# Order and waits of the pair phase in a two-branch decoder step: Gram matrices, the sample token's state steps, one table load

## The chip, the cores and the metric

The kernel runs on the 8 cores of one Trainium2 chip. Every core runs the same program on its own data and none waits for another. The metric is the device time of the slowest core in microseconds (us); a lower number is better. Each core has five engines with queues of their own: TensorE (PE, with its weight loads PEld), VectorE (DVE), ScalarE (ACT), GpSimd (POOL) and SyncE (SP, which issues DMAs here). They meet only at semaphores: an instruction can wait for a count, and its end can raise one.

## The reference, cut to what matters

One layer of a decoder with two parallel mixers, RWKV-7 time mixing and gated linear attention (GLA), then a gated feed-forward net. A prompt of 1024 tokens starts from empty state, and 8 sample tokens each continue a state of their own. The part that the change touches is the RWKV-7 recurrence, for each of 16 heads of width 64:

```python
def step(S, inp):
    r_t, w_t, k_t, v_t, kk_t, a_t = inp
    sa = jnp.einsum('bhvk,bhk->bhv', S, -kk_t)
    S = (S * w_t[:, :, None, :]
         + sa[..., None] * (kk_t * a_t)[:, :, None, :]
         + v_t[..., None] * k_t[:, :, None, :])
    o_t = jnp.einsum('bhvk,bhk->bhv', S, r_t)
    return S, o_t
...
kk = kk / jnp.maximum(jnp.sqrt(jnp.sum(kk * kk, axis=-1, keepdims=True)), 1e-12)
k = k.astype(f32) * (1.0 + (a - 1.0) * lp['k_a'].astype(f32))
```

The state S of a head is 64x64. The sample token needs one such step on a stored state.

## The kernel before, in words

A core owns the last 128 of its tokens (its prompt is shifted so that the owned tokens end it) and one sample token. It computes the recurrence over all 1024 tokens up to them, so no core needs another's state. The stages in order: norm of the input and its split into a high and a low part; four GLA heads (to about 320 us); eight head pairs of RWKV-7 (about 320 to 1014 us); output product and feed-forward net.

A head pair fills 128 partitions, 64 for each head, and the prompt is cut into 16 chunks of 64 tokens. A pair `i` has two phases:

- The first phase (`first_phase` on ACT and DVE, `projection` on PE) makes r, k, v, decay W, rate A and the norm N of the keys from the input. It is spread over 32 slots `s` (`SLOTS`). Into the same slots go the 16 state steps of the pair before: in each even slot `chunk_step` on PE multiplies the state by a chunk's map into bank 3, and `chunk_side` on DVE (L1449) makes the next state from it, which the next `chunk_step` waits for. `sample_step` does the sample token's state step of that pair: products in slot 2, three DVE operations in slot 7 (L1455, L1456, L1458), the read-out in slot 11.
- The second phase (`chunk_products` on PE, `second_phase` on ACT and DVE) makes the Gram matrices of update keys and queries for each chunk (`gram`, banks 3 and 4), masks them on DVE (`GL`, L1532), sends the result through DRAM so that the diagonal blocks lie as DVE wants them (`relay` on SP), inverts the blocks on DVE (`block_inverses`), sends them back the same way, and builds each chunk's map from them.

Which slot an operation has is worked out from PE costs by `slots()` and read from `ENDS`. With these costs the last W product is in slot 4, the last A in slot 9, the own tokens' r (R) in slot 11, N in slots 11, 12 and 14, V from slot 15 to after the last one. So DVE's decay sum (L1428, and the scan L1429) stands in slot 6, ACT's table load for Ln and Exp (L1017) in slot 10, the scaling of R (ACT) and its use (DVE L1415, L1417) in slot 12, K and AR0 and BE on DVE (L1433, L1438, L1443) in slots 24, 26 and 28.

The queues are strict: an instruction that waits holds all that stands behind it on its engine. PE's matmuls all show as L569, its transposes as L798, L808 and L831; most of ACT's work shows as L1021. Names: `AR0` are the queries kk times decay for all chunks, `AR1` the own queries r times decay for the two owned chunks, `BE` the update keys, `KE` the keys, `O` the pair's output, whose state part DVE adds (`add_state_part`, L1466) before it raises `o_ready`.

## Time and profile before

| | us |
|---|---|
| median of 3 runs | 1176.22 |
| lowest and highest | 1172.89, 1177.21 |
| profiled execution, its own time | 1183.18 |
| its span on the slowest core (core 7) | 1181.2 |
| spans of all 8 cores | 1168.7 to 1181.2 |
| PE busy in that span | 1044.0 (88%) |
| DVE, ACT, POOL busy | 467.8, 324.0, 141.7 |

```profile
PE   5699999999797898988998999989989947899996
PEclk9699898989899899999899998899899966788988
DMA  8140303030122013021111120230220172589451
```

The three lines cut the span into 40 slices of 29.5 us; a digit is a share in tenths. The first is PE's busy share, the second the share of full TensorE clock that was granted, the third the busy share of the DMA engines. The pair phase covers about slices 12 to 34.

### The profile page before, as it was taken

How to read it: one execution, taken by the hardware profiler on the slowest of the kernel's cores; microseconds unless marked ns; L12 is line 12 of the kernel's file. 1: busy time of each engine (PE TensorE's matmuls, PEld its weight loads, DVE VectorE, ACT ScalarE, POOL GpSimd, SP SyncE). 2: the span in 40 equal slices, each digit the busy share in tenths (PEclk: the TensorE clock that was granted, in tenths of full speed). 3: DMA queues.
4: the chain of work that ended last, by engine and by line, in shares of the span. 5: the costliest groups of instructions: out<-in, count | busy, mean ns of one | idle time of the engine just before them, and what ended most of it. 6: DMA issues, size and time to landing. Idle time of an engine off the chain costs nothing.

```text
span 1181.2 us, 27213 instructions; the slowest of 8 cores (1168.7 to 1181.2 us)
## 1 busy us (share of the span) xinstructions
PE 1044.0 (88%) x12400; PEld 913.6 (77%) x12400; DVE 467.8 (40%) x1044; ACT 324.0 (27%) x552; POOL 141.7 (12%) x84
## 2 busy tenths in 40 slices
PE   5699999999797898988998999989989947899996
PEld 3589696969677868878788688678787746799996
DVE  1631506060435455545454554544554542110001
ACT  4342414141343043232441430432323300210000
POOL 0000000000220122022121201210220200000000
PEclk9699898989899899999899998899899966788988
DMA  8140303030122013021111120230220172589451
GB/s 242 35 127 22 100 2 120 1 103 1 52 56 42 20 58 59 3 77 42 55 28 38 57 44 21 57 60 3 71 47 2 25 224 81 161 242 299 164 172 43
DMA packets 73619, 90.22 MB, mean 76 GB/s; under 512 B 54160, under 2 KB 56416, under 8 KB 71328
## 3 DMA queue, kind: packets, MB, share of 16 engines
q1 hardware_dynamic: 72416, 85.84, 25.8%
q0 software_dynamic: 1088, 2.64, 0.8%
q8 instruction: 98, 1.61, 0.6%
q14 instruction: 17, 0.14, 0.0%
HBM read 80.06 MB, written 8.40 MB: 75 GB/s over the span
## 4 chain that ended last, share of the span: by engine, by line
PE 74%; DVE 10%; ACT 6%; issue 6%; DMA 2%; SPq 1%; DVEq 0%; ACTq 0%
PE bank L569 72%; ACT phase L1021 3%; ACT L1017 1%; DVE phase L1429 1%; PE bank L831 1%; DVE x_low L1318 1%; DVE phase L1321 1%; ACT wv_high L1028 1%; DMA gram_relay<-phase 1%; DMA phase<-in_w_glo 1%; DMA phase<-gram_relay 1%; SPq L401 1%; DVE phase L1449 1%; PE bank L808 1%; DVE phase L1428 0%
## 5 line engine op out<-in xcount | busy, mean ns | idle before, releaser
L569 PE MATMUL bank<-phase 64*64 64x64 f32 (+3 forms) x4504 | 227.0, 237 | 44.7 <-DVE phase L1449 15.0
L569 PEld LDWEIGHTS bank<-phase 64*64 64x64 f32 (+3 forms) x4504 | 181.1, 143 | 102.1 <-issue 55.6
L569 PE MATMUL bank<-phase,kept 64*64 64x64 f32 (+2 forms) x2368 | 223.4, 272 | 13.8 <-ACT phase L1021 10.6
L569 PEld LDWEIGHTS bank<-phase,kept 64*64 64x64 f32 (+1 forms) x2368 | 192.6, 176 | 24.5 <-DMA kept<-in_consts 6.5
L569 PE MATMUL bank<-kept 128*128 128x129 f32 (+5 forms) x816 | 160.9, 333 | 13.0 <-ACT phase L1021 6.8
L569 PEld LDWEIGHTS bank<-kept 128*128 128x128 f32 (+3 forms) x816 | 109.7, 191 | 52.6 <-issue 26.4
L569 PE MATMUL bank<-kept,phase 64*64 64x64 f32 (+2 forms) x2072 | 101.0, 243 | 33.0 <-issue 32.6
L569 PE MATMUL bank<-x_high,wk_high 128*128 128x342 f32 x312 | 109.8, 352 | 19.4 <-DVE x_low L1318 16.7
L569 PEld LDWEIGHTS bank<-kept,phase 64*64 64x64 f32 (+2 forms) x2072 | 93.1, 157 | 37.7 <-issue 36.1
L1021 ACT ACTIVATE phase<-bank,kept 128x342 f32<-128x342 f32 (+2 forms) x120 | 63.2, 537 | 184.6 <-PE bank L569 183.1
L569 PE MATMUL bank<-x_low,wk_high 128*128 128x342 f32 x312 | 103.0, 330 | 0.0
L569 PE MATMUL bank<-x_high,wk_low 128*128 128x342 f32 x312 | 102.9, 330 | 0.0
L1021 ACT ACTIVATE phase<-phase 128x1025 f32<-128x1025 f32 (+4 forms) x93 | 77.1, 836 | 92.1 <-DVE phase L1638 41.8
L1021 ACT ACTIVATE phase<-bank 128x512 f32<-128x512 f32 (+1 forms) x102 | 45.3, 478 | 152.4 <-PE bank L569 102.8
L569 PEld LDWEIGHTS bank<-x_high,wk_high 128*128 128x128 f32 x312 | 61.4, 197 | 27.0 <-DVE x_low L1318 10.8
L569 PE MATMUL bank<-x_high,wv_high 128*128 128x342 f32 x216 | 80.3, 372 | 0.0
L569 PE MATMUL bank<-wv_high,x_high 128*128 128x256 f32 x256 | 73.7, 288 | 2.2 <-ACT phase L1092 2.1
L569 PE MATMUL bank<-wv_high,x_low 128*128 128x256 f32 x256 | 73.1, 286 | 0.0
L569 PE MATMUL bank<-wv_low,x_high 128*128 128x256 f32 x256 | 73.0, 285 | 0.0
L569 PE MATMUL bank<-x_low,wv_high 128*128 128x342 f32 x216 | 71.0, 329 | 0.0
L569 PE MATMUL bank<-x_high,wv_low 128*128 128x342 f32 x216 | 70.5, 326 | 0.0
L1449 DVE SCALAR_TENSOR_TENSOR phase<-bank,phase 128x64 f32<-128x64 f32 x128 | 36.0, 281 | 75.1 <-PE bank L569 74.2
(150 smaller groups left out, 1225.4 us busy)
## 6 DMA issues: line engine op xcount, KB each, us to landing
kept<-in_w_gu SPq DMA_DIRECT2D x44, 512.0 KB, 20.3
kept<-in_w_pair SPq DMA_DIRECT2D x32, 512.0 KB, 6.3
kept<-in_w_d SPq DMA_DIRECT2D x8, 1408.0 KB, 9.8
kept<-in_w_gla SPq DMA_DIRECT2D x8, 1024.0 KB, 6.7
phase<-in_xT SPq DMA_DIRECT2D x8, 513.0 KB, 10.4
kept<-in_w_gla SPq DMA_DIRECT2D x8, 512.0 KB, 7.2
gram_relay<-phase SPq DMA_DIRECT2D x16, 256.0 KB, 3.9
kept<-in_w_o SPq DMA_DIRECT2D x8, 512.0 KB, 10.3
```

Of the source, the lines that this page charges most:

```text
L401: sp.dma_start(GPAR, glapar[:, :]).then_inc(par_loaded, 16)
L569: return nc.tensor.matmul(out, lhsT, rhs, start=start, stop=stop)
L808: last = nc.tensor.transpose(bank[QUERIES_BANK[hf]][:, c * CR:(c + 2) * CR], AR0[:, cc:cc + 2, :].rearrange("p c t -> p (c t)"), IDF)
L831: last = nc.tensor.transpose(bank[TOKENS_BANK[m]][:, c * P:(c + 1) * P], src[:, (4 * (m % 2) + c) * P:(4 * (m % 2) + c + 1) * P], IDF)
L1017: nc.scalar.add_instruction(mybir.InstLoadActFuncSet(name=nc.get_next_instruction_name(), act_func_set_id=which, ins=[], outs=[]))
L1021: return nc.scalar.activation(out, in_, func, bias=bias, scale=scale)
L1028: nc.scalar.copy(dst[:, 0:n], src).then_inc(w_hi, 1)
L1318: V_.tensor_tensor(XL[:, kt, :], XR[:, kt, :], XH[:, kt, :].bitcast(F32), ALU.subtract).then_inc(x_lo, 1)
L1321: V_.scalar_tensor_tensor(XR[:, kt, 0:TS], XR[:, kt, 0:TS], GAINS[:, 0, kt:kt + 1], N_RS, ALU.mult, ALU.mult).then_inc(xn_ready, 1)
L1429: V_.tensor_tensor_scan(B, CON[:, C_RR:C_RR + T], B, 0.0, ALU.mult, ALU.add).then_inc(ldr, 1)
L1449: V_.scalar_tensor_tensor(SS[(c + 1) % 2], bank[3][:, 0:HD], DC[:, c:c + 1], NS[:, c, :], ALU.mult, ALU.add).then_inc(s_ready, 1)
```

## The change

There are three edits.

1. PE's wait at the head of the Gram matrices is split. `gram((3, 4), BE)` now waits for `be_ready`, for the first count of `ar_ready` (AR0) and for the last state step of the pair before (`s_ready`, which frees bank 3). The wait for `o_ready` moves to `queries_turned(0)`, the wait for the second count of `ar_ready` (AR1) to `own_grams`. On DVE the second phase is put in another order to go with it: the copy of DC and AR1, then the two masks of the Gram matrices, then `add_state_part`, KKB and the small copies. AR1 is now waited for before the masks.
2. The three DVE operations of the sample token's state, all in slot 7, are in slots 5, 7 and 9; PE's read-out moves from slot 11 to 13.
3. ACT's load of the Ln and Exp table moves from behind the A copy (slot 10) to just ahead of the Ln (slot 16), behind the waits for N.

```diff
@@ PE, sample_step
-                if s == 11:
+                if s == 13:
                     pe.wait_ge(smp_new, i + 1)
@@ PE, chunk_products
                 pe.wait_ge(be_ready, i + 1)
+                pe.wait_ge(ar_ready, i * 2 + 1)
                 if i:
-                    pe.wait_ge(o_ready, i)
-                pe.wait_ge(ar_ready, i * 2 + 2)
+                    pe.wait_ge(s_ready, i * (NC + 1))
...
                 def queries_turned(hf):
                     if hf:
                         pe.wait_ge(gram_ready, i * 2 + 1)
+                    elif i:
+                        pe.wait_ge(o_ready, i)
...
                 def own_grams():
                     pe.wait_ge(tr_ready, i * 4 + 3)
+                    pe.wait_ge(ar_ready, i * 2 + 2)
@@ ACT, first_phase
                     f(A, A, ACT.Copy, bias=1.0).then_inc(rate_ready, 1)
-                    tables(LN_EXP)
...
                 if s == ENDS["N", 2] + 2:
                     for b in FULL:
                         act.wait_ge(out_of[b], JOB[b, ("N", i)])
+                    tables(LN_EXP)
                     f(EM, EM, ACT.Ln).then_inc(kln, 1)
@@ DVE, chunk_side
-                if s == 7:
-
+                if s == 5:
                     dve.wait_ge(smp_bc, i + 1)
                     dve.wait_ge(smp_dec, i + 1)
                     step(V_.tensor_scalar(SW[:, i, :], SW[:, i, :], SV[:, Q_W:Q_W + 1], None, ALU.mult))
+                if s == 7:
                     step(V_.scalar_tensor_tensor(SW[:, i, :], bank[7][:, 0:HD], SV[:, Q_KA:Q_KA + 1], SW[:, i, :],
                                                  ALU.mult, ALU.add))
+                if s == 9:
                     V_.scalar_tensor_tensor(SW[:, i, :], bank[7][:, HD:2 * HD], SV[:, Q_KP:Q_KP + 1], SW[:, i, :],
                                             ALU.mult, ALU.add).then_inc(smp_new, 1)
@@ DVE, second_phase
                 if i:
-                    add_state_part(i - 1)
                     dve.wait_ge(o_done, i * OC)
                     dve.wait_ge(s_ready, i * (NC + 1))
-                    dve.wait_ge(smp_out, i)
...
                 V_.tensor_copy(DC, EP[:, :, CR])
+                V_.tensor_tensor(AR1, R3, EP[:, C0:NC, 1:CR + 1], ALU.mult).then_inc(ar_ready, 1)
+                dve.wait_ge(ar_ready, i * 2 + 2)
...
+                for hf in range(2):
+                    dve.wait_ge(gram_done, i * 2 + hf + 1)
+                    cs = slice(8 * hf, 8 * hf + 8)
+                    V_.tensor_tensor(GL[:, cs, :], by_chunks(3 + hf), over(CON[:, C_MG:C_MG + CR], 8), ALU.mult
+                                     ).then_inc(gram_ready, 1)
+                if i:
+                    add_state_part(i - 1)
+                    dve.wait_ge(smp_out, i)
                 V_.tensor_scalar(KKB, BONES, K[:, T:TS], -1.0, ALU.mult, ALU.mult)
-                V_.tensor_tensor(AR1, R3, EP[:, C0:NC, 1:CR + 1], ALU.mult).then_inc(ar_ready, 1)
...
-                for hf in range(2):
...
```

DVE from the fourth to the seventh state step (slots 6 to 12) of one pair, before; L1449 is a state step, L1428 and L1429 the decay sum, L1455 to L1458 the sample token's state:

```order
L1449 SCALAR_TENSOR_TENSOR phase<-bank3,phase 128x64 x3
L1428 TENSOR_SCALAR phase<-phase 128x1025
L1429 SCALAR_TENSOR_TENSOR phase<-kept,phase 128x1024
L1455 TENSOR_SCALAR kept<-kept 128x64
L1456 SCALAR_TENSOR_TENSOR kept<-bank7,kept 128x64
L1458 SCALAR_TENSOR_TENSOR kept<-bank7,kept 128x64
L1449 SCALAR_TENSOR_TENSOR phase<-bank3,phase 128x64 x3
```

The same place now, where L1452 is the state step, L1431 and L1432 the decay sum, L1457, L1459 and L1462 the sample's state:

```order
L1452 SCALAR_TENSOR_TENSOR phase<-bank3,phase 128x64 x2
L1457 TENSOR_SCALAR kept<-kept 128x64
L1452 SCALAR_TENSOR_TENSOR phase<-bank3,phase 128x64
L1431 TENSOR_SCALAR phase<-phase 128x1025
L1432 SCALAR_TENSOR_TENSOR phase<-kept,phase 128x1024
L1459 SCALAR_TENSOR_TENSOR kept<-bank7,kept 128x64
L1452 SCALAR_TENSOR_TENSOR phase<-bank3,phase 128x64
L1462 SCALAR_TENSOR_TENSOR kept<-bank7,kept 128x64
L1452 SCALAR_TENSOR_TENSOR phase<-bank3,phase 128x64 x2
```

Between the scan and the next state step one operation is left of three. The others stand behind the third and the fifth state step.

ACT behind the last A product (slots 9 to 16), before; the 128x1025 row ahead of the load is the A copy, the 128x131 row the scaling of R, the `x2` row Ln and Exp:

```order
L1021 ACTIVATE phase<-bank2,kept 128x341
L1021 ACTIVATE phase<-phase 128x1025
L1017 ACT_TABLE_LOAD
L1021 ACTIVATE kept<-bank6,kept 128x131
L1021 ACTIVATE phase<-phase 128x1025 x2
```

The same place now:

```order
L1024 ACTIVATE phase<-bank2,kept 128x341
L1024 ACTIVATE phase<-phase 128x1025
L1024 ACTIVATE kept<-bank6,kept 128x131
L1020 ACT_TABLE_LOAD
L1024 ACTIVATE phase<-phase 128x1025 x2
```

The load stands behind the scaling of R, and the number of loads is the same.

DVE at the head of the second phase, from the V shift on, before; L1466 adds the state part to O, L1516 copies DC, L1517 makes KKB, L1518 AR1, L1532 masks the Gram matrices:

```order
L1333 SCALAR_TENSOR_TENSOR phase<-bank1,kept,phase 128x342
L1466 TENSOR_TENSOR kept<-bank6,kept 64x128
L1466 TENSOR_TENSOR kept<-bank5,kept 64x128
L1516 COPY phase<-phase 128x16
L1517 TENSOR_SCALAR phase<-kept,phase 128x128
L1518 TENSOR_TENSOR phase<-kept,phase 128x128
L1523 COPY kept<-phase 128x1
L1524 COPY kept<-kept 128x1
L1525 COPY kept<-phase 128x1
L1532 TENSOR_TENSOR phase<-bank3,kept 128x512
L1532 TENSOR_TENSOR phase<-bank4,kept 128x512
```

The same place now (L1519 is AR1, L1527 the masks, L1470 the state part, L1532 KKB):

```order
L1336 SCALAR_TENSOR_TENSOR phase<-bank1,kept,phase 128x342
L1518 COPY phase<-phase 128x16
L1519 TENSOR_TENSOR phase<-kept,phase 128x128
L1527 TENSOR_TENSOR phase<-bank3,kept 128x512
L1527 TENSOR_TENSOR phase<-bank4,kept 128x512
L1470 TENSOR_TENSOR kept<-bank6,kept 64x128
L1470 TENSOR_TENSOR kept<-bank5,kept 64x128
L1532 TENSOR_SCALAR phase<-kept,phase 128x128
L1537 COPY kept<-phase 128x1
L1538 COPY kept<-kept 128x1
L1539 COPY kept<-phase 128x1
```

The masks stand ahead of the state part, KKB and the three small copies.

## Rows read from the trace of the kernel before

**Rows 1.** Waits over the whole span: who waited for whom, us in total, times, longest.
```profile
PE bank L569 <- DVE phase L1518: 11.5, 8, 4.3
```

**Rows 2.** Timeline of PE: start us, us, engine, line, operation, count, [idle before <-releaser].
```profile
502.29 0.33 PE L569 MATMUL bank<-phase 64*64 64x64 f32 x4 [0.88 <-DVE phase L1449]
...
507.90 0.33 PE L569 MATMUL bank<-phase 64*64 64x64 f32 x4 [1.69 <-DVE phase L1449]
```

**Rows 3.** Timeline of DVE in the same slots.
```profile
501.17 0.23 DVE L1455 TENSOR_SCALAR kept<-kept 128x64 f32<-128x64 f32 x1
501.44 0.28 DVE L1456 SCALAR_TENSOR_TENSOR kept<-bank,kept 128x64 f32<-128x64 f32 x1
501.76 0.28 DVE L1458 SCALAR_TENSOR_TENSOR kept<-bank,kept 128x64 f32<-128x64 f32 x1
501.96 0.28 DVE L1449 SCALAR_TENSOR_TENSOR phase<-bank,phase 128x64 f32<-128x64 f32 x1
...
506.76 0.35 DVE L1415 SCALAR_TENSOR_TENSOR kept<-bank,kept 128x128 f32<-128x128 f32 x1 [2.06 <-ACT kept L1021]
```

**Rows 4.** Timeline of ACT in the same slots.
```profile
505.06 1.28 ACT L1017 ACT_TABLE_LOAD   x1
506.36 0.37 ACT L1021 ACTIVATE kept<-bank,kept 128x131 f32<-128x131 f32 x1
508.39 2.15 ACT L1021 ACTIVATE phase<-phase 128x1025 f32<-128x1025 f32 x2 [1.66 <-DVE phase L1424]
```

**Rows 5.** Windows, first state step to Gram: us, busy by engine, PEclk, DMA.
```profile
493.50:523.30 29.80, 26.06 (x178) 18.46 (x178) 15.70 (x42) 12.84 (x20) 8.80 (x5) 0.94 0.18 57
574.80:604.50 29.70, 27.63 (x181) 18.88 (x181) 15.83 (x42) 12.85 (x20) 8.83 (x5) 0.89 0.20 57
...
901.90:930.30 28.40, 26.18 (x179) 17.78 (x178) 15.77 (x42) 12.85 (x20) 8.86 (x5) 0.94 0.01 3
```

**Rows 6.** Windows: the third pair behind its first long stall, then two dense ones.
```profile
583.60:593.60 10.00, 10.00 (x52) 6.43 (x52) 3.16 (x10) 6.37 (x8) 6.98 (x4) 0.66 0.57 165
512.00:522.00 10.00, 10.00 (x92) 8.37 (x90) 5.97 (x12) 1.58 (x6) 2.13 (x2) 1.00 0.01 4
1046.00:1106.00 60.00, 60.00 (x452) 60.00 (x452) 4.11 (x14) 3.91 (x14) 0.00 (x0) 0.81 0.98 313
```

**Rows 7.** Timelines of PE and DVE around the Gram matrices of the second pair.
```profile
518.58 1.22 DVE L1443 SCALAR_TENSOR_TENSOR phase<-phase 128x1025 f32<-128x1025 f32 x1
519.91 0.28 DVE L1449 SCALAR_TENSOR_TENSOR phase<-bank,phase 128x64 f32<-128x64 f32 x1
521.99 0.58 DVE L1466 TENSOR_TENSOR kept<-bank,kept 64x128 f32<-64x128 f32 x2
...
523.32 1.16 PE L569 MATMUL bank<-phase 64*64 64x64 f32 x64 [1.03 <-DVE phase L1518]
524.52 1.29 DVE L1532 TENSOR_TENSOR phase<-bank,kept 128x512 f32<-128x512 f32 x2 [1.17 <-PE bank L569]
...
527.30 0.60 PE L808 MATMUL bank<-kept,phase 128*128 128x128 f32 x4
```

**Rows 8.** Timelines of the first pair, which has no state steps beside it.
```profile
350.55 2.39 POOL L537 TENSOR_TENSOR kept<-phase 128x1024 f32<-128x1024 f32 x1
350.60 3.43 DVE L1433 SCALAR_TENSOR_TENSOR phase<-phase,kept 128x1025 f32<-128x1025 f32 x1
...
355.20 1.22 DVE L1443 SCALAR_TENSOR_TENSOR phase<-phase 128x1025 f32<-128x1025 f32 x1
357.53 1.37 PE L569 MATMUL bank<-phase 64*64 64x64 f32 x64 [4.33 <-DVE phase L1518]
```

**Rows 9.** Timeline of PE at the first product with the block inverses.
```profile
549.13 1.13 PE L569 MATMUL bank<-kept,phase 64*64 64x64 f32 x21 [3.00 <-issue]
```

**Rows 10.** Timeline of POOL and DVE in the second pair, the keys.
```profile
511.15 2.38 POOL L537 TENSOR_TENSOR kept<-phase 128x1024 f32<-128x1024 f32 x1
515.86 1.28 DVE L1433 SCALAR_TENSOR_TENSOR phase<-phase,kept 128x1025 f32<-128x1025 f32 x1
```

More of the change, by code:

```diff
@@ L1533, in second_phase @@
                                      ).then_inc(gram_ready, 1)
+                if i:
+                    add_state_part(i - 1)
+                    dve.wait_ge(smp_out, i)
+                V_.tensor_scalar(KKB, BONES, K[:, T:TS], -1.0, ALU.mult, ALU.mult)
+                dve.wait_ge(be_ready, i + 1)
+                dve.wait_ge(ke_ready, i + 1)
+                dve.wait_ge(kp_ready, i * 2 + 2)
+                V_.tensor_copy(SV[:, Q_KA:Q_KA + 1], A[:, T:TS])
+                V_.tensor_copy(SV[:, Q_R:Q_R + 1], R[:, OWN:NO])
+                V_.tensor_copy(SV[:, Q_KP:Q_KP + 1], KP[:, T:TS])
                 if i:
```

7 lines of the change are left out of this document (removed).

## The prediction, made before the changed kernel was run

> **What bounds the kernel now.** I read the page first: PE is busy for 88% of the span, so only what holds PE up counts. Then the list of waits, then the timelines of PE, DVE, ACT and POOL in one head pair, and last windows with the granted clock. A pair takes 574.8 - 493.5 = 81.3 us, from one first state step to the next, where the windows start [rows 5]. In it PE stops for more than 0.2 us at five places. Three belong to this change:
>
> - Gram stop: in slot 32 PE has run out of work and waits 1.03 us for AR1 (L1518) [rows 7]. The list gives 11.5 us over 8 pairs with a longest of 4.3 [rows 1]: one of 4.33 in the first pair [rows 8] and seven of 1.03.
> - Scan stop: 0.88 us ahead of a state product [rows 2]. DVE has just done the decay sum, and then does the three sample operations before the state step at 501.96 [rows 3].
> - Table stop: 1.69 us, three state products later [rows 2]. DVE stands with the use of R at 506.76 until ACT has scaled R [rows 3]; ACT scales it at 506.36, behind the table load at 505.06 [rows 4]. DVE's state step is queued behind that use.
>
> The fourth is the wait for the block inverses, 3.00 us [rows 9]. It ends a chain of Gram, mask, two DMA relays and DVE's inversion. All of it starts at the Gram products, so it moves with them: what is gained ahead of Gram is kept. The fifth, about 0.4 us, belongs to nothing here.
>
> PE's clock is the other thing to see. In the ten us behind the scan stop of the third pair PE is never idle and has a mean granted clock of 0.66: it is at the lower level, 1.2 GHz, for some 6.8 us of the ten, and at 2.4 GHz for the rest. In the V products the clock is 1.00 [rows 6]. All seven pairs with state steps have one such stretch between their first state step and Gram. The mean clock tells how long it was: 0.94 in four pairs, 0.88 or 0.89 in three; the second, third and last pair are shown [rows 5]. In six of the seven it begins soon behind the scan stop, in the second pair behind the table stop. Distances to Gram are 28.3 to 28.5 us in three pairs and 29.6 to 29.8 in four.
>
> **Gram, seven steady pairs.** The new wait needs BE, AR0 and the last state step. BE ends at 518.58 + 1.22 = 519.80 and the state step at 520.19, while PE is free at 523.32 - 1.03 = 522.29 [rows 7]. So the whole 1.03 goes, and margin of 2.1 us stays: 7 x 1.03 = 7.2 us. Next is the wait for `o_ready`, now at the first transpose of queries, which stood 527.30 - 523.32 = 3.98 us behind Gram's start. DVE masks from 1.20 to 2.49 us behind that start and adds the state part in 0.58 more [rows 7]: done at about 3.1 us, with 0.9 us to spare. DVE's DC and AR1 stand ahead of the masks, but DVE has them done before Gram's products end. The masks keep their place behind Gram, so the relay starts earlier by the same 1.03. The own Grams, which now wait for AR1, come far behind the masks, which stand behind AR1 on DVE: nothing.
>
> **Gram, first pair.** BE ends at 356.42; Gram could start 0.14 later, at 356.56 instead of 357.53 [rows 8]: 0.97 us. The rest of that 4.33 us stop stays. The table load buys nothing here: it moves from ahead of R's scaling to ahead of the Ln, and both lie on the same chain to K and BE.
>
> **Sample steps.** From the end of the scan three operations take 501.96 - 501.17 = 0.79 us; one with its own wait takes 501.76 - 501.44 = 0.32 [rows 3]. The state step comes 0.47 us earlier, the stop shrinks from 0.88 to 0.41: 7 x 0.47 = 3.3 us. The two moved operations, 0.23 and 0.28 us, stand in slots where DVE waited for PE. What they could delay is the next state step, so at most 0.5 us a pair if that cover were missing. PE's read-out moves with them and nothing waits for it before slot 31.
>
> **Table load and clock.** R's scaling could start at 505.06 in place of 506.36, 1.30 us earlier [rows 4], and DVE's use of R, N's second clamp and the state step follow. PE then goes on at 507.90 - 1.30 = 506.60. It is free at 507.90 - 1.69 = 506.21 [rows 2], or 0.47 earlier with the scan stop shortened. So the second pair gains 1.30 in all up to there, 0.83 more than the sample steps give, and a stop of about 0.86 stays. In pairs with the half-clock stretch ahead of this point PE arrives late by itself: the last pair is idle for 28.40 - 26.18 = 2.22 us, less 1.03 and 0.88 leaves 0.31 for this stop and all others, the third pair has 0.16 [rows 5]. There the edit alone gives at most that.
>
> The load now stands ahead of Ln: it waits for N, then costs 1.28 us of ACT. Ln was at 508.39 [rows 4]; N comes 1.3 earlier and the load takes 1.28, so it stays at about 508.4 and its Exp ends at 510.5. K needs it on DVE at 515.86 [rows 10]. If PE gains 3 us, K is due at about 512.9, still later. Cost nothing.
>
> The Trainium skill, "ScalarE: Activation LUTs", section "What ACT_TABLE_LOAD costs", puts a switch of set at about 1283 ns for the load and about 1380 ns for a drain, together about 2.66 us. The trace has the load and the next ACTIVATE 1.30 us apart [rows 4]; no drain shows. By the page R would come 2.66 us earlier, the stop of 0.86 would be gone, and the sum would be up to 7 x 0.86 = 6 us larger. I go by the row.
>
> The unknown is the clock. If no half-clock stretch is left, every pair is bound by the chain over R: Gram at 28.4 - 1.30 - 1.03 = 26.1 us behind the first state step. From the short pairs that is 0.83 beyond the two terms above, from the four long ones (29.7) another 1.3: at most 7 x 0.83 + 4 x 1.3 = 11.0 us. If each stretch stays as it is, PE is the bound: only those small rests, at most 0.2 in each of the short pairs, and some in the second, about 1 us. The stretch followed a stop of 0.88 in six pairs of seven; the stop will be half as long, which may or may not do. I take the middle of the two, 5.5 us.
>
> **Sum.** 7.2 + 1.0 + 3.3 + 5.5 = 17.0 us of an execution of 1183.18 (span 1181.2 and 2 around it), 1.44%. Of the median 1176.22 that is 16.9: **1159 us**. Slowest against slowest core moves by some us with where the half-clock stretches fall (spans of the cores: 1168.7 to 1181.2).
>
> **The rivals.**
> - *The stretches stay.* PE's products in slots 6 to 14 are small and sparse whether or not DVE stalls, which speaks for it; against it, the clock keeps 1.00 through the same kind of work in slots 0 to 5. Gain 7.2 + 1.0 + 3.3 + 1 = 12.5: 1163.7 us. 30%.
> - *All stretches go.* 7.2 + 1.0 + 3.3 + 11.0 = 22.5: 1153.7 us. A brake stands near: in the first pair K took 3.43 us instead of 1.28 because POOL's product of keys had begun 0.05 earlier [rows 8, 10]. In steady pairs POOL is done at 513.53. With PE ahead by 2.8 us K would start at 513.1, and wait 0.4, which the state step behind it can bear. So it is no more than the end of this gain. 15%.
> - *The end is slower:* the dense stretches lose clock. While PE was full, the feed-forward net had 0.81 granted for 60 us, the V products 1.00 for 10 us [rows 6]. The cores' stops now spread the load; with fewer stops on all eight, the pair phase could be held to 0.81 as well. Of a pair's 81.3 us 549.13 - 523.32 = 25.8 are the relay chain [rows 7, 9] and 2.6 the three stops; the other 52.9 would take 52.9 x (1/0.81 - 1) = 12.4 us more. PE's 22.8 us of work inside the chain would take 5.3 more, 2.3 beyond its 3.00 us stop. That is 14.7 a pair: from 1.2 of the seven pairs on it eats the 17 us, and all seven would give 1159 + 103 = 1262. Against it: the densest 10 us now show no sign. 2%. On this the Trainium skill, "TensorE: Matmul & The Clock Gate", Part 1, says that a die goes to 13/16 once three of its cores run dense matmuls; the feed-forward row agrees and the V row does not.
> - *Nothing measurable:* the o_ready wait takes the place of Gram's if the masks and the state part take over 0.9 us more than I count, and the moved sample operations cost what they save. It would leave the first pair's 1.0 and the clock term of 1 to 5.5 us: 1170 to 1174. 5%.
>
> **How the numbers follow.** My forecast, part of the stretches gone, has 48%. The lower end is all stretches gone and 2 to 3 us of luck in the slowest core: 1151. The upper end is all staying, plus a core with unlucky stretches: 1167. Outside of that are about 2 in 10. What a measurement can tell from no change is about 0.5%, 5.9 us, so faster means under 1170.3. All of the first three cases are faster; of the nothing-measurable one a tenth, and of the others almost none. Faster 0.93, same 0.05, slower 0.02.
>
> **What would show it.** Right: no wait of PE's Gram matmuls for AR1 in steady pairs and about 3.4 us left in the first; the scan stop at 0.4; R scaled right behind the A copy; about 26 to 28 us from first state step to Gram; the stop for the block inverses still near 3 us. Wrong: PE waiting at the first query transpose; a scan stop still near 0.9; mean clock in those stretches still 0.88 to 0.94 in all seven; K over 2 us long in steady pairs; 0.81 anywhere in the pair phase.

## The result, and the profile after

The changed kernel has a median of 1167.13 us over six runs (1156.72 to 1260.84) and the kernel before, on the same chip, 1176.64 us. Three of the six, at 1175, 1201 and 1261 us, ran with a lower clock on part of the cores and are left out of the ratio. The ratio is **0.9852, interval 0.9825 to 0.9879**: 1.5% faster. The forecast of 1159 was a ratio of 1159 / 1176.2 = 0.9854. Measured once more beside the kernel before (`after2`) the same kernel gave 0.9903 (0.9882 to 0.9924), so 1.0 to 1.5% is the measured size. The profiled execution took 1158.97 us, its span on core 6 is 1157.2.

The first view is the list of waits of the changed kernel: who waited for whom, us in total, times, longest. `issue` marks stops for which the profile shows nothing that was waited for; the stop at the block inverses is one of them.

```profile
PE bank L569 <- issue: 35.3, 11, 5.4
...
PE bank L569 <- DVE phase L1452: 11.7, 29, 0.9
...
PE bank L569 <- DVE phase L1446: 3.2, 1, 3.2
```

PE's wait for AR1, 11.5 us in eight pairs [rows 1], is gone from the list. What is left of it is the single 3.2 us for L1446, which is BE, in the first pair. The waits for the state step (L1449 before, L1452 now) are 11.7 us, where the same list of the kernel before had 15.0; their longest fell from 1.7 to 0.9.

The timeline of PE in the second pair, whose first state step is at 496.58, answers to [rows 2, 7, 9].

```profile
504.99 0.33 PE L569 MATMUL bank<-phase 64*64 64x64 f32 x4 [0.47 <-DVE phase L1452]
...
509.66 0.33 PE L569 MATMUL bank<-phase 64*64 64x64 f32 x4 [0.69 <-DVE phase L1452]
...
522.53 1.16 PE L569 MATMUL bank<-phase 64*64 64x64 f32 x64
...
548.51 1.30 PE L569 MATMUL bank<-kept,phase 64*64 64x64 f32 x19 [3.17 <-issue]
```

The scan stop is 0.47 instead of 0.88, the table stop 0.69 instead of 1.69, and the Gram products at 522.53 have no bracket behind them: PE did not wait. The stop for the block inverses is 3.17.

DVE in the same pair, which answers to [rows 3, 7, 10]:

```profile
502.14 2.29 DVE L1432 TENSOR_TENSOR_SCAN phase<-kept,phase 128x1024 f32<-128x1024 f32 x1
504.35 0.26 DVE L1459 SCALAR_TENSOR_TENSOR kept<-bank,kept 128x64 f32<-128x64 f32 x1
504.64 0.28 DVE L1452 SCALAR_TENSOR_TENSOR phase<-bank,phase 128x64 f32<-128x64 f32 x1
...
508.51 0.35 DVE L1418 SCALAR_TENSOR_TENSOR kept<-bank,kept 128x128 f32<-128x128 f32 x1 [1.18 <-ACT kept L1024]
...
516.14 1.71 DVE L1436 SCALAR_TENSOR_TENSOR phase<-phase,kept 128x1025 f32<-128x1025 f32 x1
...
522.38 0.28 DVE L1519 TENSOR_TENSOR phase<-kept,phase 128x128 f32<-128x128 f32 x1
...
523.82 1.29 DVE L1527 TENSOR_TENSOR phase<-bank,kept 128x512 f32<-128x512 f32 x2 [1.15 <-PE bank L569]
525.02 0.58 DVE L1470 TENSOR_TENSOR kept<-bank,kept 64x128 f32<-64x128 f32 x2
```

The scan (L1432) shows in the trace as TENSOR_TENSOR_SCAN. One sample operation (L1459) is left between it and the state step. AR1 (L1519) ends after the Gram products have begun, and nothing is held by it. The state part ends at 525.60, 3.07 us behind Gram's start; PE's next transposes follow V products without a stop. K (L1436) takes 1.71 where it took 1.28, of which more below.

ACT, which answers to [rows 4]:

```profile
507.16 1.06 ACT L1024 ACTIVATE phase<-phase 128x1025 f32<-128x1025 f32 x1
508.13 0.35 ACT L1024 ACTIVATE kept<-bank,kept 128x131 f32<-128x131 f32 x1
510.12 1.28 ACT L1020 ACT_TABLE_LOAD   x1 [1.65 <-DVE phase L1427]
511.42 2.16 ACT L1024 ACTIVATE phase<-phase 128x1025 f32<-128x1025 f32 x2
```

R is scaled right behind the A copy. Ln stands 511.42 - 496.58 = 14.84 us behind the first state step; before it was 508.39 - 493.47 = 14.92 (the first state step was at 493.47): it stayed, as worked out.

Windows from the first state step to the Gram products, as in [rows 5]: us, busy by engine (PE, PEld, DVE, ACT, POOL), granted clock, DMA share, GB/s.

```profile
496.58:524.50 27.92, 26.60 (x247) 19.05 (x247) 15.77 (x38) 12.73 (x20) 8.85 (x5) 1.00 0.18 62
653.80:683.00 29.20, 28.57 (x251) 20.16 (x251) 16.07 (x39) 12.73 (x20) 8.87 (x5) 0.94 0.17 59
810.70:840.00 29.30, 28.67 (x243) 19.74 (x242) 14.84 (x36) 12.72 (x20) 8.83 (x5) 0.88 0.17 58
892.17:922.00 29.83, 29.67 (x174) 19.17 (x174) 14.07 (x33) 12.44 (x20) 8.84 (x5) 0.77 0.00 1
```

In the second pair the clock is 1.00: there is no half-clock stretch. The others have one of 3.4 us (0.94), one of 6.8 us (0.88) and one of 13.7 us (0.77).

**All eight cores.** One core is a small sample, so the stretches and distances were counted in the 7 pairs with state steps on each of the 8 cores, 56 for a kernel. A stretch is a time at half clock (1.2 GHz) between the first state step and Gram. "Distance" is from the first state step on DVE to DVE's first mask of the Gram products, less 1.30 us. The mask starts 1.28 us behind the start of Gram in the changed kernel and 1.20 in `before`, `before2` and `minus_gram`, so by the start of Gram itself these three stand 0.10 higher (28.38 in `before`) and all others 0.02. The second-last column is the mean over the pairs without a stretch. "Long" are stretches of 13.6 us and more.

| kernel | none | 3.4 us | 6.8 us | long | scan stop | distance, none | distance, mean |
|---|---|---|---|---|---|---|---|
| before | 5 | 17 | 29 | 5 | 0.88 | 28.28 | 29.33 |
| before, again | 1 | 21 | 30 | 4 | 0.88 | 28.30 | 29.34 |
| changed | 22 | 22 | 8 | 4 | 0.47 | 25.95 | 26.98 |
| changed, again | 32 | 9 | 5 | 10 | 0.47 | 25.98 | 27.33 |
| `minus_gram` | 31 | 11 | 11 | 3 | 0.47 | 26.97 | 27.90 |
| `minus_sample` | 9 | 20 | 23 | 4 | 0.88 | 25.95 | 27.74 |
| `minus_table` | 15 | 27 | 8 | 6 | 0.47 | 27.35 | 28.46 |
| `waits_only` | 37 | 9 | 6 | 4 | 0.47 | 25.96 | 26.71 |
| `r_late` | 37 | 11 | 3 | 5 | 0.47 | 25.95 | 26.71 |
| `ke_late` | 48 | 1 | 3 | 4 | 0.47 | 25.92 | 26.49 |
| `r_ke` | 32 | 11 | 8 | 5 | 0.47 | 25.17 | 26.41 |
| `scan_split` | 49 | 1 | 3 | 3 | 0 | 26.54 | 26.99 |
| `all3` | 50 | 0 | 0 | 6 | 0 | 25.17 | 25.84 |
| `all4` | 53 | 0 | 0 | 3 | 0 | 24.62 | 24.98 |

### The profile page after: what moved, and what is told of

The parts are those of the page before. It is cut to its first block, busy times and chain, and to the rows that moved or that the text cites. A ratio compares the mean times of both kernels' runs of the same rounds, so it can differ in the third digit from the quotient of the medians.

```text
span 1157.2 us, 27238 instructions; the slowest of 8 cores (1144.0 to 1157.2 us)
## 1 busy us (share of the span) xinstructions
PE 1031.5 (89%) x12400; PEld 901.5 (78%) x12400; DVE 469.5 (41%) x1044; ACT 322.6 (28%) x552; POOL 143.0 (12%) x84
## 4 chain that ended last, share of the span: by engine, by line
PE 75%; DVE 10%; issue 5%; ACT 5%; DMA 3%; SPq 1%; DVEq 0%; ACTq 0%
PE bank L569 73%; ACT phase L1024 2%; DMA gram_relay<-phase 1%; DMA phase<-in_w_glo 1%; DVE phase L1432 1%; DVE x_low L1321 1%; ACT L1020 1%; DVE phase L1324 1%; PE bank L834 1%; DMA phase<-gram_relay 1%; ACT wv_high L1031 1%; DVE phase L1452 1%; SPq L401 1%; DVE phase L1600 0%; PE bank L810 0%
## 5 line engine op out<-in xcount | busy, mean ns | idle before, releaser
L569 PE MATMUL bank<-phase 64*64 64x64 f32 (+3 forms) x4504 | 228.0, 238 | 33.0 <-DVE phase L1452 11.7
L569 PE MATMUL bank<-phase,kept 64*64 64x64 f32 (+2 forms) x2368 | 208.2, 263 | 14.1 <-DMA kept<-in_consts 7.0
L569 PEld LDWEIGHTS bank<-phase,kept 64*64 64x64 f32 (+1 forms) x2368 | 180.3, 168 | 24.2 <-DMA kept<-in_consts 7.0
L1452 DVE SCALAR_TENSOR_TENSOR phase<-bank,phase 128x64 f32<-128x64 f32 x128 | 36.0, 281 | 72.2 <-PE bank L569 71.5
```

Of the source, the lines that this page charges most:

```text
L569: return nc.tensor.matmul(out, lhsT, rhs, start=start, stop=stop)
L1452: V_.scalar_tensor_tensor(SS[(c + 1) % 2], bank[3][:, 0:HD], DC[:, c:c + 1], NS[:, c, :], ALU.mult, ALU.add).then_inc(s_ready, 1)
```

## The experiments

Times, each over the kernel before on the same chip:

| kernel | ratio | interval |
|---|---|---|
| changed kernel, again (`after2`) | 0.9903 | 0.9882 to 0.9924 |
| kernel before, against itself (`before2`) | 0.9978 | 0.9960 to 0.9996 |
| `minus_gram` | 0.9926 | 0.9896 to 0.9955 |
| `minus_sample` | 0.9935 | 0.9911 to 0.9959 |
| `minus_table` | 0.9933 | 0.9907 to 0.9960 |
| `waits_only` | 0.9869 | 0.9835 to 0.9904 |
| `r_late` | 0.9849 | 0.9812 to 0.9885 |
| `ke_late` | 0.9839 | 0.9812 to 0.9865 |
| `r_ke` | 0.9792 | 0.9747 to 0.9836 |
| `scan_split` | 0.9823 | 0.9792 to 0.9855 |
| `all3` | 0.9742 | 0.9702 to 0.9783 |
| `all4` | 0.9716 | 0.9694 to 0.9737 |

The kernel before against itself gives 0.9978 with an interval that leaves out 1. The changed kernel's two ratios, 0.9852 and 0.9903, differ by 0.005, and their intervals do not meet. So a ratio here can be off by 0.002 to 0.003, and two kernels that differ by less than that are not told apart by time alone. The traces' distances tell them apart more finely: 28.28 and 28.30 in two traces of the same kernel. `minus_gram`, `minus_sample`, `minus_table` and `waits_only` were measured side by side on one chip, the changed kernel not among them; `waits_only`, whose distance is the same to 0.01 us, stands for it there.

### One edit undone at a time

**`minus_gram`**: Gram waits for AR1 and for `o_ready` again, and DVE makes the state part, KKB and the small copies ahead of the masks.

```diff
-                pe.wait_ge(ar_ready, i * 2 + 1)
 ...
-                    pe.wait_ge(s_ready, i * (NC + 1))
+                    pe.wait_ge(o_ready, i)
+                pe.wait_ge(ar_ready, i * 2 + 2)
```

> The changed kernel with the first edit undone: PE's Gram products wait again for o_ready and for AR1, and DVE's second phase has its old order. The sample steps and the table load stay as changed. Theory A (each stop adds by itself): Gram waits 1.0 us again in seven pairs and 1.0 more in the first, the time is 8.2 us above the changed kernel's, a ratio of about 0.992 to the kernel before. Theory B (the edits share their gain, since pairs are bound elsewhere as well): 3 us or less above the changed kernel, 0.987.

The wait is back, in its list of waits and in the timeline of PE (third pair, first state step at 659.44):

```profile
PE bank L569 <- DVE phase L1519: 11.4, 8, 4.2
...
686.48 0.70 PE L569 MATMUL bank<-phase 64*64 64x64 f32 x33 [1.02 <-DVE phase L1519]
```

Distance without a stretch is 26.97 against 25.95, 1.02 more in each pair (1.10 by the start of Gram itself). So the term of 1.03 is right and is not shared with the other edits. In the first pair the stop is 4.24 on the median core against 3.18, 1.06 more. Ratio 0.9926, that is 0.0057 or 6.7 us above `waits_only`, against 8.2 expected.

**`minus_sample`**: the three sample operations are together in slot 7 again, and PE's read-out in slot 11.

```diff
-                if s == 5:
+                if s == 7:
 ...
-                if s == 7:
 ...
-                if s == 9:
```

> The changed kernel with the second edit undone: all three sample operations in slot 7, the read-out in slot 11. Theory A (the half-clock stretch of PE follows the length of the scan stop): the stop is 0.94 us again and every pair with state steps has a stretch at half clock again, several of 6.8 us; 3.3 us for the stop and 2 to 5 for the clock, 5 to 8 us above the changed kernel, ratio 0.990 to 0.992. Theory B (the stretches come from the small products, or went with the table stop): the stretches stay as in the changed kernel, in about half of the pairs, and only the stop comes back where PE bounds, 2 to 3 us, ratio 0.987.

The scan stop is 0.88 in the timeline of PE again (0.94 was expected), here on core 2:

```profile
662.83 0.37 PE L569 MATMUL bank<-phase 64*64 64x64 f32 x2 [0.88 <-DVE phase L1452]
```

The instructive number is the distance in pairs without a stretch: 25.95, exactly as in the changed kernel. There the chain over R is the bound and the 0.41 us are worth nothing. But only 9 pairs of 56 are without a stretch, against 22 and 32, and the mean distance is 27.74 against 26.98 and 27.33. What the edit buys is bought by way of the clock: 0.4 to 0.8 us a pair, 3 to 5 us in seven. It was expected that every pair would have a stretch again; 47 of 56 have one. Ratio 0.9935, 0.0066 or 7.8 us above `waits_only`.

**`minus_table`**: the load of the logarithm's table is ahead of R's scaling again.

```diff
+                    tables(LN_EXP)
 ...
-                    tables(LN_EXP)
```

> The changed kernel with the third edit undone: the table load stands behind the A copy again. Theory A: the state step behind the use of R starts 14.1 us behind the pair's first in all pairs and cores, as before the change, in place of 12.75, and PE stops there for 0.6 to 2.0 us; since this chain bounds all pairs but those with long half-clock stretches, the time is 7 x 1.3 = 9 us above the changed kernel, 7 at least, ratio 0.991 to 0.993. Theory B (PE was late there by its clock, so the load had little to give): 1 to 3 us above, 0.987.

PE's timeline in one of its pairs (first state step at 820.18):

```profile
834.69 0.33 PE L569 MATMUL bank<-phase 64*64 64x64 f32 x4 [2.12 <-DVE phase L1452]
```

With the scan stop shortened and the table not moved, this stop grows from 1.69 to 2.12: PE only gets there sooner. The distance without a stretch is 27.35, 1.40 more than in the changed kernel. The mean distance puts the move at 1.1 to 1.5 us a pair, 8 to 10 us in seven, more than either other edit. By time it can't be told from the sample steps: ratio 0.9933, 0.0064 or 7.6 us above `waits_only`.

In the first pair the stop ahead of Gram is 3.4 us where the changed kernel has 3.2, so the move buys something there too:

```profile
PE bank L569 <- DVE phase L1446: 3.4, 1, 3.4
```

**`waits_only`**: the new waits of PE, but DVE's second phase in the old order.

```diff
+                    add_state_part(i - 1)
 ...
+                V_.tensor_scalar(KKB, BONES, K[:, T:TS], -1.0, ALU.mult, ALU.mult)
 ...
+                dve.wait_ge(ar_ready, i * 2 + 2)
```

> The changed kernel with DVE's second phase in its old order (state part, DC, KKB, AR1, small copies, then the masks), and only the waits of PE moved; DVE waits for AR1 itself ahead of the masks. Theory A (the gain is the waits': DVE reaches the masks at about 1.1 us behind Gram's start, when the products end): the same time as the changed kernel within 1.5 us, ratio 0.985 to 0.987. Theory B (the masks are held by what stands ahead of them, and the relay with them): 0.3 to 0.7 us a pair, 3 to 5 us above the changed kernel, 0.988 to 0.989.

DVE's timeline: the last operation ahead of the masks, and the masks (L1537).

```profile
523.47 0.14 DVE L1529 COPY kept<-phase 128x1 f32<-128x1 f32 x1
523.76 1.29 DVE L1537 TENSOR_TENSOR phase<-bank,kept 128x512 f32<-128x512 f32 x2 [0.15 <-PE bank L569]
```

DVE waits 0.15 us for Gram before the masks even with all the old work ahead of them. So the new order on DVE is worth nothing here, and only PE's shorter list of waits counts: distance 25.96, ratio 0.9869, between the two measurements of the changed kernel.

### What holds the changed kernel back

**`r_late`**: DVE's use of R waits five slots longer, so that the state steps do not queue behind it.

```diff
-                    if b == 2 and s == ENDS["R", 6] + 1:
+                    if b == 2 and s == ENDS["R", 6] + 6:
```

> The changed kernel with DVE's use of R (two operations, 0.5 us) in slot 17 in place of 12, so no state step stands behind ACT's scaling of R. In the changed kernel the table stop is 0.69 us in pairs without a half-clock stretch and none in the others. Theory A (a brake stands right behind): the table stop is gone everywhere, but K on DVE comes before POOL has ended its product of keys, 20.2 us behind the first state step, waits for that end and shows 2.3 us or more in place of 1.28 to 1.7, and PE stops 0.4 to 0.7 us two state steps later; the time is within 2 us of the changed kernel, ratio 0.984 to 0.987. Theory B (the lock on K is harmless, as in the changed kernel): each pair without a stretch gains the whole 0.69, 2 to 4 us below the changed kernel, ratio 0.982.

The table stop is gone from all pairs, and the distance is 25.95 as before the edit. The timelines of DVE and POOL show what took its place:

```profile
508.61 2.39 POOL L537 TENSOR_TENSOR kept<-phase 128x1024 f32<-128x1024 f32 x1
...
509.62 2.47 DVE L1436 SCALAR_TENSOR_TENSOR phase<-phase,kept 128x1025 f32<-128x1025 f32 x1
...
512.34 0.50 PE L569 MATMUL bank<-phase 64*64 64x64 f32 x8 [0.73 <-DVE phase L1452]
```

K starts 1.01 us into POOL's product of keys and ends at about 512.1, 1.09 behind POOL's end at 511.00: its own work of 1.28 took place almost wholly after POOL had finished. PE, which needs the state step behind K, now stops 0.73 us there in place of the 0.69 at R. This is the brake that the prediction named as the end of the gain, and it is a full one.

**`ke_late`**: POOL makes the keys behind AR1, with the store that stood behind them now ahead.

```diff
+                pool.wait_ge(ar_ready, i * 2 + 2)
+                nc.gpsimd.tensor_tensor(KE, KP[:, 0:T], B, ALU.mult).then_inc(ke_ready, 1)
```

> The changed kernel with POOL's product of keys behind AR1 and nothing else moved. Theory A (the port between POOL and DVE costs only in the first pair): K is 1.28 us in the seven steady pairs, where it was 1.7 in those without a stretch, with no gain; in the first pair Gram's stop falls from 3.2 to about 1.1 us, and the 6.8 us of half clock behind it goes, 3 to 5 us below the changed kernel, ratio 0.981 to 0.983. Theory B (the gain of r_ke came from the steady pairs): within 1.5 us of the changed kernel, 0.984 to 0.986.

K takes 1.28 in all 64 pairs, so the lock is gone. The stop at R remains, and the distance, 25.92, is that of the changed kernel: K was not what bound it as long as R's use was late. What changed in the first pair is as expected: its stop ahead of Gram falls from 3.2 to 1.1, and the 6.8 us of half clock that stood around it on all eight cores of both traces of the changed kernel is gone from all eight.

```profile
PE bank L570 <- DVE phase L1447: 1.1, 1, 1.1
```

Ratio 0.9839 against 0.981 to 0.983 expected; the changed kernel had 0.9903 on the same chip (`after2`). That 48 pairs are without a stretch, where the changed kernel had 22 and 32 with the same stops, is not explained.

**`r_ke`**: both together.

> As r_late, and POOL's product of keys waits for AR1, so that it runs behind K, AR0 and BE of DVE and not beside them; POOL's store of the state of the pair before goes ahead of it. Theory A (POOL's product is what lengthens K): K is 1.28 us in all pairs with state steps and in the first pair too, where it was 3.43; in the first pair Gram comes 2.1 us earlier, and with the table stop gone 2 to 4 us more go in the other seven: 4 to 6 us below the changed kernel, ratio 0.980 to 0.982. Theory B (K is long for another reason, or the late product holds DVE's small copies and the scores): K stays above 1.6 us, or PE stops ahead of the scores, and the time is the changed kernel's or above, 0.986.

DVE and POOL in the second pair:

```profile
509.65 2.39 POOL L535 TENSOR_TENSOR phase<-phase 128x1024 f32<-128x1024 f32 x1
...
513.02 1.28 DVE L1437 SCALAR_TENSOR_TENSOR phase<-phase,kept 128x1025 f32<-128x1025 f32 x1
...
519.67 2.38 POOL L541 TENSOR_TENSOR kept<-phase 128x1024 f32<-128x1024 f32 x1 [1.43 <-DVE phase L1520]
```

POOL's product of keys (L541) comes behind K, AR0 and BE, and the distance falls to 25.17, by 0.78, where each of the two edits alone left it at 25.9. Ratio 0.9792. In the first pair Gram came 2.1 us earlier, as expected, but K still took 2.5 to 2.6 us, against 1.28 expected: there it falls onto POOL's product before the keys (L535), which was not moved. That was a miss.

**`scan_split`**: the changed kernel with DVE's scan in two halves, a state step between them.

```diff
+                    V_.tensor_tensor_scan(B[:, 0:T // 2], CON[:, C_RR:C_RR + T // 2], B[:, 0:T // 2], 0.0,
+                                          ALU.mult, ALU.add)
+                if s == ENDS["W", 2] + 4:
+                    V_.tensor_tensor_scan(B[:, T // 2:T], CON[:, C_RR + T // 2:C_RR + T], B[:, T // 2:T], 0.0,
+                                          ALU.mult, ALU.add).then_inc(ldr, 1)
```

> The changed kernel with the scan in two halves in slots 6 and 8, all else as changed. ACT's Exp of the decays, the A copy and the scaling of R wait for the second half, which ends some 0.6 us later than the whole scan did. Theory A (the state step behind the use of R is bound by ACT's chain): the scan stop is gone, but the table stop grows from 0.69 to about 1.8 us in pairs without a stretch, that state step comes at 13.3 to 13.5 us in place of 12.75, and the time is 0 to 4 us above the changed kernel, ratio 0.985 to 0.989. Theory B (every stop taken away is gained): 3 us below the changed kernel, 0.982.

DVE and PE, third pair (first state step at 578.62), and the window up to Gram:

```profile
584.19 1.22 DVE L1432 TENSOR_TENSOR_SCAN phase<-kept,phase 128x512 f32<-128x512 f32 x1
...
585.62 0.28 DVE L1456 SCALAR_TENSOR_TENSOR phase<-bank,phase 128x64 f32<-128x64 f32 x1
585.82 1.22 DVE L1435 TENSOR_TENSOR_SCAN phase<-kept,phase 128x512 f32<-128x512 f32 x1
...
592.26 0.33 PE L569 MATMUL bank<-phase 64*64 64x64 f32 x4 [1.25 <-DVE phase L1456]
...
578.62:606.50 27.88, 25.98 (x244) 18.46 (x244) 15.12 (x38) 12.76 (x20) 8.85 (x5) 1.00 0.18 62
```

No stop at the scan is left, and the stops behind it grow instead: 0.48 at ACT's A copy and 1.25 at R. The chain over R even got longer, 26.54 against 25.95. Yet the mean distance is 26.99, no worse than the changed kernel's 26.98 and 27.33, and the ratio 0.9823 no worse than its two. The half-clock stretches paid for the longer chain: 49 pairs have none, against 22 and 32. The expectation had the state step behind R right (13.3 us behind the first, found 13.31) and the time too high, since it left the clock out; the time is that of its other theory, which is wrong, as the stop moved on and was not gained. The count points to the scan stop as what brings most stretches on, though `ke_late` reached 48 with that stop in place. The cleaner pair is `r_ke` and `all3`, next.

**`all3`** is `r_ke` with the scan in halves.

> As r_ke, and the decay sum's scan is in two halves of 512 columns in slots 6 and 8, with a state step between. Theory A (half-clock stretches follow the stops of PE in these slots): the scan stop of 0.47 is gone, PE has no stop over 0.2 us between first state step and Gram, at least 40 of the 56 pairs of the eight cores have no half-clock stretch there against 22 in the changed kernel, and the time is 7 to 11 us below the changed kernel, ratio 0.976 to 0.979. Theory B (the stretches come from the small products of those slots whether PE stops or not): as many pairs as in the changed kernel have one, and only the 0.47 goes where PE bounds: 5 to 7 us below, 0.980.

Stretches of 3.4 and 6.8 us: none in 56 pairs, where `r_ke`, which differs by the scan alone and ran on the same chip, had 19; six long ones stay. Distance 25.17 as in `r_ke`, mean 25.84 against 26.41, ratio 0.9742. So at the same distance without a stretch, 0.57 us a pair come from the clock.

**`all4`** also moves both Exp of the decays behind the tanh and the copy of A on ACT, which removes the stop of 0.47 us that PE had there in `all3`.

```diff
-                if s == ENDS["W", 2] + 5:
```

> As all3 (use of R late, POOL's product of keys late, scan in halves), and ACT makes the two Exp of the decays behind the tanh and the copy of A in place of ahead of them. In all3 PE stops 0.47 us at the last state product before the N products, where the tanh of A's last third stands behind 2.1 us of Exp. Theory A (that queue is the stop): the 0.47 is gone in all pairs, nothing else is late since the keys have 1 us to spare on POOL, 7 x 0.47 = 3.3 us below all3, ratio 0.970 to 0.973. Theory B (the stop is handed on to the next wait, N or the decays for K): the same as all3 within 1 us, 0.974.

ACT's order in the second pair (the row with x3 is the A copy and both Exp), and the windows of the second pair and of the last:

```profile
492.32 3.10 ACT L1025 ACTIVATE phase<-phase 128x1025 f32<-128x1025 f32 x3
495.33 0.35 ACT L1025 ACTIVATE kept<-bank,kept 128x131 f32<-128x131 f32 x1
...
483.69:511.00 27.31, 27.15 (x252) 19.79 (x252) 16.17 (x40) 12.74 (x20) 8.92 (x5) 1.00 0.18 63
868.25:897.00 28.75, 28.59 (x146) 17.84 (x146) 12.83 (x33) 11.71 (x15) 5.86 (x3) 0.70 0.01 1
```

PE is busy for 27.15 of 27.31 us: nothing here is left but its own work. Ratio 0.9716, as expected: 2.8% against the kernel before (1137.68 against 1171.84 us). The last pair has a long stretch, with a mean clock of 0.70, though PE had no stop ahead of it that is longer than 0.2 us.

### The two kernels once more

**`after2`**, the changed kernel again:

> The changed kernel itself once more, beside the kernel before and two further versions on one chip. Expected by every theory: the ratio of the first measurement, 0.985, within its interval of 0.9825 to 0.9879; what is above that is the spread between chips, against which the other versions' few us are to be held.

Ratio 0.9903, outside the 0.9825 to 0.9879 that was expected. Its pairs are as fast in themselves (25.98), but it had ten long stretches where the first trace had four, some 5.7 us each, on cores 4 and 5 five of them; those two have the longest spans, 1160.9 and 1159.5. This may be part of the difference between 0.9852 and 0.9903, 6 us; only one execution of each set has a trace, so it is not shown.

**`before2`**, the kernel before again:

> The kernel before, unchanged, once more with a profile. In its first profiled execution the feed-forward net ran at less than the full clock: between 1040 and 1120 us its eight cores have mean granted clocks of 0.85 to 0.93, and the changed kernel's have 1.00. The four kernels that ran together on one chip (minus_gram, minus_sample, minus_table, waits_only) have 0.88 to 0.95 there, the seven on two other chips 1.00. Theory A: that clock goes with the chip, or the hour, and not with the change. On a chip where others had 1.00 this kernel shows 1.00 on all cores in that window, the profiled execution is some 8 to 12 us shorter than the first one (about 1171 to 1175 in place of 1183.18), and the pair period stays at 81.5 us. Theory B: the clock there is the kernel's own, held down because its cores come to the net in another order or closer together. Then this run shows 0.85 to 0.93 again and about 1180. If the chip is one of the kind of the first, both expect below 1.00 and the run tells nothing apart. Against itself its ratio should be 1.000 within 0.003 in both; a wider departure says how far the ratios of the other runs can be trusted. Both expect about 51 half-clock stretches in 56 pairs with state steps, and the scan stop at 0.88 us in each.

Windows from 1040 to 1120 us, in the feed-forward net: `before` and then `before2` on core 7, the changed kernel and then `minus_gram` on core 0.

```profile
1040.00:1120.00 80.00, 80.00 (x627) 80.00 (x627) 5.57 (x19) 5.58 (x20) 0.00 (x0) 0.85 0.82 256
```

```profile
1040.00:1120.00 80.00, 80.00 (x706) 80.00 (x706) 6.45 (x22) 7.41 (x23) 0.00 (x0) 0.98 0.83 257
```

```profile
1040.00:1120.00 80.00, 80.00 (x718) 80.00 (x718) 6.15 (x21) 7.26 (x22) 0.00 (x0) 1.00 0.73 249
```

```profile
1040.00:1120.00 80.00, 80.00 (x654) 80.00 (x653) 5.57 (x19) 6.39 (x19) 0.00 (x0) 0.90 0.64 212
```

Theory A holds: the lower clock in the net is not the old kernel's own, since the same program has 0.98 to 1.00 on all cores in this run. Nor is it cured by the change, since all four kernels of the first set, which ran on one chip and have at least two of the three edits, have 0.88 to 0.95. The profiled execution took 1178.19, not the 1171 to 1175 expected: the net was faster by the amount named (160.0 us from the last state step to the end, mean of the cores, against 170.0), but its slowest core, core 0, lost time in the pairs, 494.3 us for six against a mean of 490.2.

## Why the prediction came out as it did

**Where the 24 us between the profiled executions went.** 1183.18 - 1158.97 = 24.2 is more than the 17.0 forecast, and it would be wrong to credit it to the change. Means over the eight cores, from one landmark to the next:

| | before | before, again | changed | changed, again |
|---|---|---|---|---|
| start to the first mask | 360.7 | 362.3 | 362.8 | 360.0 |
| to the first state step | 52.1 | 52.1 | 52.7 | 53.0 |
| six pairs | 489.2 | 490.2 | 476.0 | 477.1 |
| last pair and last steps | 103.1 | 104.2 | 100.5 | 100.4 |
| output product and net | 170.0 | 160.0 | 159.5 | 159.3 |
| sum | 1175.0 | 1168.7 | 1151.5 | 1149.9 |

The pairs give 15 to 18 us. The 10 us in the last part are the clock of the net in one execution. Between executions without that lower clock the sum of all parts falls by 17 to 19 us, which the forecast of 17.0 fits. The first pair's gain does not show in the sum up to the first mask, which differs by 1.6 and 2.8 us between two traces of one kernel. Of the slowest of eight cores 1.0 to 1.5% is measured, since which core is last depends on its long stretches.

**Gram, steady pairs.** 1.03 forecast, 1.02 by undoing it; no wait at the first transposes of queries; the state part done 3.07 us behind Gram's start against 3.1.

**Gram, first pair: the gain was larger, because the table load was not free of effect there.** Forecast: 0.97 gained by the shorter wait, nothing by the table load, about 3.4 left. Found: 3.2 left. The shorter wait is worth 1.06 (`minus_gram`), and the table load 0.25 (3.43 in `minus_table`, 3.18 in the changed kernel, on the median core); together they lead from the 4.50 that six of the eight cores had before, 4.33 being the slowest core's. So "the table load buys nothing here" was wrong by 0.25 us. What it changed is the order at K:

```profile
357.71 1.28 DVE L1436 SCALAR_TENSOR_TENSOR phase<-phase,kept 128x1025 f32<-128x1025 f32 x1
359.02 3.28 DVE L1441 TENSOR_TENSOR phase<-phase 128x1024 f32<-128x1024 f32 x1
...
357.82 3.40 POOL L537 TENSOR_TENSOR kept<-phase 128x1024 f32<-128x1024 f32 x1
```

K began 0.11 us ahead of POOL's product and took its own 1.28; POOL's then had to wait, took 3.40 instead of 2.39, and AR0 behind K was held in its turn, 3.28 us in place of 1.21. The block has moved from K to AR0, which stands on the same path to BE, so most of the stop stays. This is no accident of one trace. POOL led by 0.04 to 0.07 us on all eight cores of both traces of the kernel before and of `minus_table`; K led by 0.08 to 0.11 on all cores of the changed kernel, `minus_gram`, `minus_sample` and `waits_only`, which have the load moved.

**Sample steps: the mechanism right, the term mis-sized.** The stop is 0.47, not 0.41: the remaining operation takes 504.64 - 504.35 = 0.29 as counted, but it starts 504.35 - 496.58 = 7.77 us behind the first state step, where the first of the three started at 501.17 - 493.47 = 7.70 [rows 3]. More to the point, the 3.3 us were counted as time saved at the stop. In pairs without a stretch they are worth 0, in pairs with one of 3.4 or 6.8 us 0.3, and most of their 3 to 5 us come from stretches that no longer happen.

**Table load: the mechanism right, the stop off by 0.17.** By distance it is the largest edit. R's use comes earlier and the stop is 0.69 against 0.86 forecast, because the state step behind R comes 14.43 - 13.08 = 1.35 us earlier (1.30 forecast), while PE is free only 0.35 earlier (0.47 forecast; the two starts are 507.90 - 493.47 and 509.66 - 496.58, each less its stop). The distance under the chain over R was forecast at 26.1 and is 25.95. From the load to the next ACTIVATE are 511.42 - 510.12 = 1.30 us here too. By the 2.66 us of the Trainium skill, "ScalarE: Activation LUTs", section "What ACT_TABLE_LOAD costs", the stop would have gone wholly, and it did not.

**Clock: right in kind and nearly in size.** Taking each class of pair by itself, the change saves 28.28 - 25.95 = 2.33 without a stretch (1.03 + 1.30, as worked out), 28.66 - 26.75 = 1.9 with one of 3.4 us and 29.50 - 28.20 = 1.3 with one of 6.8 us. With the mix of stretches that the kernel before had, that makes 1.49 us a pair, 10.4 us in seven, against 7.2 + 3.3 + 1 = 11.5 for the rival in which the stretches stay. The shift in the mix adds 27.84 - 26.98 = 0.86 a pair, 6.0 us, where the forecast had 5.5 - 1 = 4.5: part of the stretches gone, as assumed. In the repeat it is 0.51 and 3.6 us. That the forecast's 5.5 came near was a guess between two bounds that bore out, and the middle of 1 and 11.0 would have been 6.0.

The single terms can't be credited one by one. Sample steps, table load and clock were forecast at 3.3 + 5.5 = 8.8 us together. Found are 29.33 - 26.98 - 1.02 = 1.33 us a pair or 9.3 in seven, and 6.9 in the repeat, so their sum fits. But undone one at a time the two edits cost 0.76 + 1.48 = 2.24 us a pair against the first trace of the changed kernel, more than the 1.33 that they bring together: presumably each takes away stops and stretches that the other would have shortened as well, which no run here takes apart.

**K and POOL: right.** K was forecast to be held 0.4 us once PE was ahead by 2.8; 22 and 32 of 64 pairs show 1.71 in place of 1.28, as many as have no stretch. As forecast the state step behind it bears this, and `r_late` shows a gain ahead of K ending there.

**Dense stretches losing clock: not seen.** There was no granted clock of 0.81 ahead of the net on any core of the changed kernel, nor in `all4`, which is denser still. (The kernel before had it for 26 us between 147 and 357 us on cores 6 and 7, in its first profiled execution, and `minus_sample` for 3.5 us near 212 us.) In the price of this rival the three stops were put at 2.6 us a pair; 1.03 + 0.88 + 1.69 are 3.6, so the rest is 51.9 and not 52.9 us, which changes it by 0.2 us a pair. The page named beside that rival, "TensorE: Matmul & The Clock Gate", Part 1 of the Trainium skill, has a die go to 13/16 soon after a third core runs dense matmuls. In the net, with PE full on all cores or nearly, five of fourteen traces go that way (0.85 to 0.95 over these 80 us) and nine do not (0.98 to 1.00), with the same code.

## What to carry to other kernels

- A wait that covers more than its instruction reads was worth the idle time it ended here, and that could be read off before the change: 1.03 a pair.
- A stop of half a microsecond in a sparse stretch of matmuls can cost more through the clock behind it than by its own length; so it can pay to split the long operation that causes it. Splitting the scan brought 0.57 us a pair once R's use and POOL's product were out of the way (`r_ke` to `all3`), and made up for a longer chain of waits in `scan_split`.
- When two operations of DVE and POOL with two inputs each lie within a microsecond of each other, count either as blocked, and plan their order, not only their ends. Two brakes that hide each other must be removed together: `r_late` and `ke_late` alone left the distance at 25.9, both brought it to 25.17.

## What was not expected of the hardware

- **The lock between DVE and POOL.** K with its own 1.28 us takes 1.71, 2.47 or 3.43 us, depending on how far into POOL's 2.39 us it starts. In all three cases it ends 1.09 us behind POOL (517.85 and 516.76; 512.09 and 511.00; 354.03 and 352.94 [rows 8]), and AR0 with its 3.28 us 1.08 behind. "SBUF — State Buffer" of the Trainium skill, section "SBUF: two separate sides", has whichever starts first hold the shared ports for its whole instruction while the other blocks. The rows of K agree, and so does POOL's 3.40 where K had started 0.11 us ahead of it.
- **Half clock behind short stops.** With a scan stop of 0.88 us 106 of 112 pairs of the kernel before had a stretch at 1.2 GHz; with 0.47, 58 of 112 of the changed kernel; with 0.88 again (`minus_sample`), 47 of 56; with no stop at the scan, 16 of 168 (`scan_split`, `all3`, `all4`), 12 of them long. In `ke_late`, with 0.47, only 8 of 56 had one, so the stop's length alone does not decide.
- **Long stretches of 13.7 to 17.1 us** come in 3 to 10 of 56 pairs of every kernel and begin 2.7 to 3.1 us behind the first state step, on any core and in any pair. In all 66 of them PE had no stop over 0.4 us in the 10 us ahead. One costs 31.40 - 25.95 = 5.5 us in the changed kernel, 3.3 in the kernel before and 6.6 in `all4`. Their cause stays open; no edit here moved their number beyond chance.
- **The clock of the net goes with the chip or the execution**, at 0.85 to 0.95 or at 0.98 to 1.00 for the same code, worth 10 us. A comparison of two profiled executions can hide or feign that much.
